# A decoder block on eight cores: first projection units in turns of two input pieces, and other orders for loads, recurrence, gate products and end

### Which function is being tuned?

```python
n1 = rmsnorm(x, norm1_w)                      # x: 1 x 1024 x 1024
h = n1 @ w_in
dn_qkv, dn_a, dn_b, dn_gate, sb_qkv, gate_logits = split(h)
dq, dk, dv = split(silu(causal_dwconv(dn_qkv, dn_conv_w)), 3)      # 8 heads of 128
beta = sigmoid(dn_b);  g = -exp(A_log) * softplus(dn_a + dt_bias)
o_dn = gated_delta_rule(l2norm(dq), l2norm(dk), dv, g, beta)       # S = 0 at the first chunk
#   S_t = exp(g_t) S_{t-1} + beta_t k_t (v_t - exp(g_t) S_{t-1}^T k_t)^T,  o_t = S_t^T q_t
o_dn = rmsnorm(o_dn, dn_norm_w) * silu(dn_gate)
o_sb = stick_breaking_attention(sq, sk, sv)
mixed = sigmoid(gA) * (o_dn @ w_proj_dn) + sigmoid(gB) * (o_sb @ w_proj_sb)
x = x + mixed @ w_out
u = causal_dwconv(rmsnorm(x, norm2_w) @ ffn_w_up, ffn_conv_w);  gate, up = split(u, 2)
x = x + (silu(gate) * up) @ ffn_w_down        # 2816 wide
return rmsnorm(x, norm_f_w)
```

### Which lines change?

Seven things are changed at once. The order of the first units becomes keys and values in turns of two input pieces in half 0; the value weights are loaded and split after piece 1 instead of piece 3 or 5. Beta's sigmoid moves ahead of the other decay tables, the own-query sigmoid ahead of the second value half, and TensorE waits for `eglast` instead of `beta`. The convolution slots of the keys move. The recurrence leaves out what is done with the zero state in chunk 0. One more gate load and the first gate product move into the first block; in the second, the ring's first loads and three small loads come later. The output projection's first unit waits for each piece of `mix`, and its sums of squares stand between the products. In the end the residual is added before the last down product, and that product, the squares and the final scaling go by halves.

```diff
-CONV_START[DN_K, 0] += 3
+CONV_START[DN_K, 0] += 4
+CONV_START[DN_K, 1] += 2
...
-                            if half == 0 and k == 3:
+                            if half == 0 and k == 1:
                                 load_unit(sp, DN_V)
...
-                    for U, half in FIRST_ORDER:
-                        if half == 0:
-                            pe.wait_ge(hi_split, hi_made(U))
-                            pe.wait_ge(*lo_made(U))
...
+                    for k in range(0, KB, 2):
+                        for U in (DN_K, DN_V):
+                            if k == 0:
+                                pe.wait_ge(hi_split, hi_made(U))
+                                pe.wait_ge(*lo_made(U))
+                            first_parts(U, 0, (k, k + 1))
+                    first_parts(DN_K, 1, range(KB))
+                    sum_squares(1, 1)
+                    pe.wait_ge(tab_dve, TAB_DVE["wab"])
+                    ab_products(0)
+                    ab_products(1)
+                    token_factors(1)
+                    first_parts(DN_V, 1, range(KB))
...
-                        if i == 5:
+                        if i == 1:
                             split_hi(act, DN_V)
...
                     split_hi(act, 3)
-                    for half in (0, 1):
-                        conv_sig(act, 0, DN_V, half)
+                    conv_sig(act, 0, DN_V, 0)
+                    act.activation(tab[:, :, BETA, :], ab[:, HEADS:, :], ACT.Sigmoid).then_inc(tab_act, 1)
                     q_sig(act, 0)
+                    conv_sig(act, 0, DN_V, 1)
                     g_sig(act, 0)
                     decays()
...
-                    v.wait_ge(tab_act, TAB_ACT["beta"])
+                    v.wait_ge(tab_act, TAB_ACT["eg"])
...
-            if part == 0:
-                pe.wait_ge(delta_vec, step(h, D_DVE, f"s{n - 1}" if n else "s_init"))
+            if part == 0 and n:
+                pe.wait_ge(delta_vec, step(h, D_DVE, f"s{n - 1}"))
                 pe.matmul(dbank[1][:, chunk(0)], ck[:, chunk(n)], S[:, :], start=True,
                           stop=True).then_inc(delta_products, 1)
...
-                    for g in range(OWN_RING):
+                    for g in range(OWN_RING + 1):
                         load_own(sp, FIRST_GATE + g)
...
+                    pe.wait_ge(gemm_read, 2 * BIG_UNITS * HEADS - 1)
+                    own_products(pe, FIRST_GATE, OWN, n1_own)
...
-                    for m in range(KB):
-                        if m == 0:
-                            pe.wait_ge(mixed, KB)
-                        tail_unit(OUT + m, mix)
+                    for k in range(KB):
+                        pe.wait_ge(mixed, k + 1)
+                        tail_unit(OUT, mix, [k])
...
-                        if f == DOWN_LAG:
-                            residual()
+                    residual()
+                    last_down()
...
-                    for i in (0, 1):
-                        v.scalar_tensor_tensor(out=x2[:, halves(i)], in0=dbank[i], scalar=rstdf, in1=nfw[:, halves(i)],
-                                               op0=ALU.mult, op1=ALU.mult).then_inc(finals, 1)
+                    v.scalar_tensor_tensor(out=x2[:, halves(1)], in0=dbank[1], scalar=rstdf, in1=nfw[:, halves(1)],
+                                           op0=ALU.mult, op1=ALU.mult).then_inc(finals[1], 1)
```

More of the change, by code:

```diff
@@ L97, in delta_steps @@
     for n in range(8):
-        pe += [f"ks{n}", f"vn{n}", f"ds{n}"]
-        dve += ["s_init"] * (n == 0) + [f"r{n}"] + [f"s{n}"] * (n < 7)
+        pe += [f"ks{n}"] * (n > 0) + [f"vn{n}", f"ds{n}"]
+        dve += [f"r{n}"] * (n > 0) + [f"s{n}"] * (n < 7)
         act += [f"vn{n}"]
@@ L113 @@
 TAB_DVE = numbered(["wab", "ab", "y", "neg", "negabs", "softplus", "step", "G", "left", "nbeg"])
-TAB_ACT = numbered(["exp", "ea", "ln", "eg", "egl", "eglast", "beta"])
+TAB_ACT = numbered(["exp", "ea", "ln", "beta", "eg", "egl", "eglast"])
 SILUS = numbered(["v0", "v1", "k0", "k1", "q", "g"])
 CONVS = numbered([f"{name}{j}" for name in ("v", "k") for j in range(DN_TAPS)])
-FIRST_SILUS = numbered(["k0", "k1", "v0", "v1", "q", "g"])
+FIRST_SILUS = numbered(["k0", "k1", "v0", "q", "v1", "g"])
 FIRST_CONVS = numbered([f"{name}{j}" for name in ("k", "v") for j in range(DN_TAPS)])
@@ L316, in splits_at @@
             return made
-        LOW_SLOT = {SB_K: LEVEL_SLOT, DN_V: HALF_DONE[DN_V, 1] + 1, DN_K: CHUNK_SLOT + 14, SB_V: HALF_DONE[SB_V, 1] + 1}
+        LOW_SLOT = {SB_K: LEVEL_SLOT, DN_V: HALF_DONE[DN_V, 1] + 1, DN_K: CONV_START[DN_K, 1] + 5, SB_V: HALF_DONE[SB_V, 1] + 1}
         def low_splits_at(h, t):
@@ L634, in pe_delta @@
             if part == 1:
-                pe.wait_ge(delta_vec, step(h, D_DVE, f"r{n}"))
                 if n == 0:
+                    pe.wait_ge(delta_vec, step(h, D_DVE, f"Y{LEVELS - 1}"))
                     pe.wait_ge(delta_act, step(h, D_ACT, f"K{LEVELS - 1}"))
-                pe.matmul(dbank[1][:, chunk(1)], Y[:, chunk(n)], rr[:, :], start=True,
+                else:
+                    pe.wait_ge(delta_vec, step(h, D_DVE, f"r{n}"))
+                pe.matmul(dbank[1][:, chunk(1)], Y[:, chunk(n)], rr[:, :] if n else vb[:, chunk(0)], start=True,
                           stop=True).then_inc(delta_products, 1)
@@ L829, in vec_delta @@
             n, part = chunk_at(t)
-            if part == 0:
-                if n == 0:
-                    v.memset(S[:, :], 0.0).then_inc(delta_vec, 1)
+            if part == 0 and n:
                 v.wait_ge(delta_products, step(h, D_PE, f"ks{n}"))
@@ L837, in vec_delta @@
                 v.wait_ge(delta_products, step(h, D_PE, f"ds{n}"))
-                v.scalar_tensor_tensor(out=S[:, :], in0=S[:, :], scalar=col(EGLAST, n),
-                                       in1=dbank[1][:, chunk(2)], op0=ALU.mult, op1=ALU.add).then_inc(delta_vec, 1)
+                if n == 0:
+                    v.tensor_copy(S[:, :], dbank[1][:, chunk(2)]).then_inc(delta_vec, 1)
+                else:
+                    v.scalar_tensor_tensor(out=S[:, :], in0=S[:, :], scalar=col(EGLAST, n),
+                                           in1=dbank[1][:, chunk(2)], op0=ALU.mult, op1=ALU.add).then_inc(delta_vec, 1)
             if t == NORM_SLOT + 1:
@@ L990, in build @@
         LAST_SLOTS = HALF_DONE[SB_K, 1] + 1
+        FRAME_STEPS = KB
         def first_slots(h):
@@ L1137, in _ @@
                     split_lo(pool, 2)
-                    for half in (0, 1):
-                        conv_silu(pool, 0, DN_V, half)
+                    conv_silu(pool, 0, DN_V, 0)
+                    q_silu(pool, 0)
+                    conv_silu(pool, 0, DN_V, 1)
+                    g_silu(pool, 0)
                     split_lo(pool, 3)
-                    q_silu(pool, 0)
-                    g_silu(pool, 0)
                     split_lo(pool, 4)
@@ L1183, in ab_products, with first_parts @@
                         mm.then_inc(ab_sum, 1)
-                    SUMS_AFTER = {(DN_V, 0, 2): (0, 0), (DN_V, 0, 7): (0, 1), (DN_K, 1, 7): (1, 0)}
+                    SUMS_AFTER = {(DN_V, 0, 5): (0, 0), (DN_V, 0, 7): (0, 1), (DN_K, 1, 7): (1, 0)}
                     FACTORS_AFTER = (DN_K, 1, 6)
-                    for U, half in FIRST_ORDER:
-                        if half == 0:
-                            pe.wait_ge(hi_split, hi_made(U))
-                            pe.wait_ge(*lo_made(U))
[L1191 to L1197, removed]
+                    def first_parts(U, half, ks):
+                        for k in ks:
                             pe.wait_ge(n_lo, KB * half + k + 1)
@@ L1222, in _ @@
                     pe.wait_ge(tab_dve, TAB_DVE["nbeg"])
-                    pe.wait_ge(tab_act, TAB_ACT["beta"])
+                    pe.wait_ge(tab_act, TAB_ACT["eglast"])
                     for h in range(HEADS):
@@ L1284, in decays @@
                                        ACT.Exp).then_inc(tab_act, 1)
-                        act.activation(tab[:, :, BETA, :], ab[:, HEADS:, :], ACT.Sigmoid).then_inc(tab_act, 1)
                     for half in (0, 1):
@@ L1299, in _ @@
                         for t in range(first_slots(h)):
+                            act_delta(act, h, t)
                             act_attn(act, h, t)
-                            act_delta(act, h, t)
                             if h < HEADS - 1:
@@ L1436, in build @@
             x2 = carve(D)
-            sumf, rstdf = carve(1), carve(1)
+            sumf, rstdf, biasf = carve(2), carve(1), carve(1)
+            x2_sq = n2[:, :, :].rearrange("p k c -> p (k c)")
             n2w = sb("n2w", [P, KB], F32, tail_ctx)
@@ L1443, in build @@
             d_lo = w_lo + [sb("d_lo2", [P, KB, P], F32R, tail_ctx)]
-            down_bank = psum[:, 6:8, :].rearrange("p b n -> p (b n)")
             taps = sb("taps", [P, 2 * FB, FFN_TAPS], F32, tail_ctx)
@@ L1465, in build @@
             down_done, sum_done = sem("down_done"), sem("sum_done")
-            finals, stored = sem("finals"), sem("stored")
```

(76 more changed lines are left out.)

### Where does the old version spend its time?

The page is one execution under the profiler, slowest core; times in us unless marked ns, Lnnn a source line. Parts: engine busy times, 40 slices in busy tenths (PEclk is TensorE's granted clock), DMA queues, the critical chain, the costliest instruction groups (busy, mean ns, idle before and its releaser), DMA issues. The chain is left out here.

```text
span 864.8 us, 14805 instructions; the slowest of 8 cores (859.6 to 864.8 us)
## 1 busy us (share of the span) xinstructions
PE 835.4 (97%) x5672; PEld 709.4 (82%) x5672; DVE 562.6 (65%) x1307; ACT 374.6 (43%) x894; POOL 259.7 (30%) x219
## 2 busy tenths in 40 slices
PE   6998999999999999999999999999978999999997
PEld 5787878887887788788878877887878899999996
DVE  5772875678386747847783876578353523588886
ACT  7547333643644283445437343733543320333233
POOL 8041332142223313320431332142201100255553
PEclk9998999999999999999999999999998999999999
DMA  8431220030104003000401030030047638799992
GB/s 249 147 99 49 50 73 26 24 102 22 50 1 122 25 26 97 27 25 25 122 1 50 23 100 25 26 98 1 1 112 233 196 126 278 261 305 311 326 318 96
DMA packets 21845, 91.85 MB, mean 106 GB/s; under 512 B 3088, under 2 KB 4368, under 8 KB 16016
## 3 DMA queue, kind: packets, MB, share of 16 engines
q1 hardware_dynamic: 21776, 90.92, 33.2%
HBM read 90.38 MB, written 0.52 MB: 105 GB/s over the span
## 5 line engine op out<-in xcount | busy, mean ns | idle before, releaser
L355 PE MATMUL psum<-n_hi,w_hi 128*128 128x512 f32 x512 | 227.8, 445 | 5.7 <-DVE n_lo L1314 3.7
L355 PE MATMUL psum<-n_hi,w_lo 128*128 128x512 f32 x512 | 203.3, 397 | 0.0
L355 PE MATMUL psum<-n_lo,w_hi 128*128 128x512 f32 x512 | 202.9, 396 | 0.0
L355 PEld LDWEIGHTS psum<-n_hi,w_lo 128*128 128x128 f32 x512 | 96.8, 189 | 23.2
L355 PEld LDWEIGHTS psum<-n_hi,w_hi 128*128 128x128 f32 x512 | 97.9, 191 | 19.3 <-DVE n_lo L1314 6.7
L355 PEld LDWEIGHTS psum<-n_lo,w_hi 128*128 128x128 f32 x512 | 98.1, 192 | 10.4
L860 POOL TENSOR_TENSOR scratch<-scratch,level_mask 128x512 f32<-128x512 f32 x32 | 41.5, 1298 | 205.0 <-DVE scratch L766 101.9
L304 POOL TENSOR_TENSOR w_lo<-w_raw,w_hi 128x1024 fp32r<-128x1024 f32 x30 | 71.9, 2396 | 79.3 <-ACT w_hi L298 79.3
L337 PE MATMUL psum<-n_own,wo 128*128 128x130 f32 (+1 forms) x640 | 81.9, 282 | 6.2 <-DMA wo<-w_own 4.3
L337 PEld LDWEIGHTS psum<-n_own,wo 128*128 128x128 f32 x640 | 78.5, 197 | 7.9 <-DMA wo<-w_own 4.6
L1547 PEld LDWEIGHTS psum<-scratch,ring 128*128 128x128 f32 x704 | 81.8, 190 | 2.0 <-issue 0.4
(11 more groups left out here) (277 smaller groups left out, 1524.8 us busy)
## 6 DMA issues: line engine op xcount, KB each, us to landing
ring<-w_tail SPq DMA_DIRECT2D x45, 1024.0 KB, 7.0
wo<-w_own SPq DMA_DIRECT2D x40, 512.0 KB, 7.6
w_raw<-w_frame SPq DMA_DIRECT2D x32, 512.0 KB, 3.7
scratch<-x_t SPq DMA_DIRECT2D x16, 256.0 KB, 9.5
x_own<-x_t SPq DMA_DIRECT2D x1, 520.0 KB, 14.4
nfw<-norm_f SPq DMA_DIRECT2D x1, 512.0 KB, 4.2
out<-scratch SPq DMA_DIRECT2D x2, 256.0 KB, 2.1
taps<-ffn_conv SPq DMA_DIRECT2D x1, 66.0 KB, 4.8
```

Source lines behind the costliest of these rows:

```text
L355: mm = pe.matmul(frame_bank(U, half), w[U % 2][:, k, :], a[:, k, halves(half)], start=(k == 0 and j == 0), stop=(k == KB - 1 and j == 2))
```

### How fast was the old version?

| | |
|---|---|
| runs before | 867.2 us median (866.85 to 931.86) |
| profiled execution, slowest core | 864.8 us |
| busy PE, PEld, DVE, ACT, POOL | 835.4, 709.4, 562.6, 374.6, 259.7 us |
| PE busy from 0 to 21.6 us | 14.85 us, granted clock 0.94 |
| PE busy from 65 to 87 us | 18.60 of 22 us, clock 0.84 |
| PE busy from 200 to 400 us | 198.60 of 200 us, clock 1.00 |
| PE busy from 630 to 670 us | 33.09 of 40 us, clock 0.92 and 0.91 |
| PE busy from 855 to 865 us | 3.38 us |

### What happened to the run time?

Run time went down by 2.4%.

The changed kernel takes 847.2 us (median of 5 runs, 845.55 to 909.84) against 867.2 us before. The ratio is 0.976, with a 95% interval from 0.974 to 0.978: faster; the medians differ by 20.0 us. The experiments ran later on two chips where in most executions some pairs of cores had a granted clock of 0.96 and the kernel before took 886 and 887 us; they are therefore compared by stretches, as medians over the cores with a mean clock of at least 0.985.

The account below looks back on a forecast made before the run. TensorE sets the pace, busy 835.4 of 864.8 us, so gains come from holes and the slower clock after them. Six terms sum to 22.5 us, taken as 21.5 for losses to next waits: 845.7 us, range 841 to 852.

Parts of the forecast that it names:

- Start: Start of the kernel: with values beside keys each input piece feeds twice the work, shortening split-input waits; net 4 us.
- stand about 2 us for the value weights: Start of the kernel: value weights now come first, so TensorE waits about 2 us for them, within the net 4 us.
- Into the first head: Entry to the first head: decay tables ready before TensorE arrives, so wait and clock loss go; 6.4 us.
- Recurrence: Eight heads: one product of about 0.23 us less in each, 1.9 us, and about 1 us of remainder waits.
- Into the last head: Entry to the last head: gate-weight waits of 4.3 us, other idle and slow matmuls shrink; 6 us.
- The other idle of about 2 us: Entry to the last head: TensorE idle of about 2 us besides the gate-weight waits, listed towards the 6 us.
- Output projection: Output projection after the merge: a gain of 1.2 us, given without further detail.
- End: End of the kernel: idle filled by the residual, final work partly on ScalarE, half the squares ahead; 2 us.
- the 0.8 us expected ahead of the last down product: End of the kernel: 0.8 us of TensorE idle would be filled by the residual.
- the 1.2 us expected behind the last matmul: Kernel's tail: half of 1.41 us now on ScalarE, and half of the 1.03 us of squares moved ahead.

### Why was the prediction right in its time and wrong in several of its terms?

The kernel went from 867.2 to 847.2 us; 845.7 was forecast, from six terms. No single part explains it: TensorE was busy for 97% of the span, and the change closed holes at six places. The two largest gains are the order of the decay tables (6.1 us, shown by putting that order back alone) and the slots of the key convolutions (5.3 us in seven heads, 4.6 of them in six, shown in the same way). Four of the six terms were off, by 0.8 to over 2 us, two up and two down, and largely cancelled: that the total came so close is in part luck.

**Start, forecast 4 us: about right.** TensorE waited for split input in pieces while keys alone used each piece. In turns with the values, each piece feeds six matmuls instead of three. In the profiled executions the decay products came 2.8 us earlier, 3.8 counted from the first product. With the old start put back alone, they began at 37.2 us, against 32.2 to 33.8 in six kernels with the new one. The forecast had TensorE stand about 2 us for the value weights; it stood 0.5 to 1.5 us on six of the eight cores. On the two others it began late instead, at 10.7 and 10.8 us. The clock loss at the start did not go: on six cores some 5 to 13 of the first matmuls ran at 0.43 us a step, the lower of the two clock levels.

**Into the first head, forecast 6.4 us, got 6.1: right in its size** (its three parts add up to 6.6: a wait of 4.1 us, 0.9 us on eight transposes and 0.2 us on each of eight matmuls). With the old order put back alone, TensorE waited 4.1 us for the tables, head 0 began 3.9 us later behind the decay products and then took 2.3 us more, as its first matmuls ran at the lower level: eight transposes took 1.97 us instead of 1.09. The forecast named only two table loads and a sigmoid. The rows show that the chain began earlier, with 4.0 us in which ScalarE waited for GpSimd, which made a low split of 2.4 us before the small product that ScalarE needed; how much of the 6.1 us is owed to moving that split, and how much to the earlier sigmoid, no run took apart. The table loads took 1.28 us each. The Trainium skill, "ScalarE: Activation LUTs", section "What ACT_TABLE_LOAD costs", gives about 1283 ns for one; the trace agrees.

**Recurrence, forecast 2.9 us, and this was the step that failed.** It said: a product of 0.23 us less in each of eight heads, and about 1 us of the waits for the remainder. The six middle heads alone gained 4.8 us (469.9 to 465.0), and the first one about 0.9 (3.2 in all, less the 2.3 of the clock). With the work on the zero state put back alone they lost only 0.2 us: a new wait of 0.26 us per head, for the copy of the first state, had taken the product's place. With the convolution slots back alone they took 469.6 us instead of 465.0, and with ScalarE's old order alone 468.0. The forecast had priced the slots by the waits that the profile books, 2.6 us in all. But here only half of a late result was booked as a wait. The piece of one chunk from the product of keys and state to the product with the remainder took 1.77 us instead of 1.14, of which 0.37 was booked; part of the rest is that each of these two products lasted 0.49 us instead of 0.39. ScalarE's order was not in the sum at all. The gains do not add: the order is worth 2.9 us with the new slots, and with the old ones the order and the zero state together are worth 0.3 (469.9 against 469.6).

**Into the last head, forecast 6 us, got 3.7.** With the old entry put back alone the stretch from head 7 to the merge grew by 3.2 us. The waits for gate weights fell from 3.8 to 5.5 us on each core to 0.7 to 2.1 on seven cores; on core 2, the slowest, they fell only from 4.2 to 3.9. The other idle of about 2 us, which the forecast counted as saved, was not: the waits of 1.3 and 0.7 us at the old block change are gone, but the first gate product now stands ahead of the block change, so VectorE reaches the eviction of the last keys only behind that product and the block change, and TensorE waits 1.8 us for it on every core. The forecast was read from the core with the largest loss: that core alone gained 6.0 us in the stretch (78.4 to 72.4), the others between 0.7 and 4.8. The cover for the weights worked; what failed is the size, read from one core, and the idle that only changed its place.

**Output projection, forecast 1.2 us, got 2.0** (0.9 by starting on the first piece of `mix`, 1.1 by the sums of squares between the products). Nothing else was changed on TensorE in these stretches, and they measured 14.3 and 16.7 us in all seven kernels with the change, against 15.2 and 17.7 before; no run took them apart.

**End, forecast 2 us, got 1.0.** Of the 0.8 us expected ahead of the last down product, the residual gave 1.1: its transposes had taken 1.9 us early in the MLP, and at their new place they lengthened the way from the last up to the last down product by only 0.8 us (3.84 to 4.60), as they filled the wait of 0.8 us that stood there. Another 0.4 us came from a part that the forecast did not have. Before, a table load of 1.28 us stood ahead of the norm's factor, and TensorE waited for that factor in the MLP's second unit; with the load ahead of the merge the wait is gone. Against this stood a loss that the forecast did not have either: five of the eight cores wait 0.2 to 1.6 us for tail weights early in the MLP, where none did before, and the MLP from its third unit on takes 93.0 to 95.0 us by core instead of 93.0 on all, 0.75 more in the median. All seven kernels with the change show such waits on some core, also the one with the old order of the gate and ring loads, so that order alone is not their cause; the cause stays open.

Of the 1.2 us expected behind the last matmul, 0.2 came. The rows there show a wait of 0.25 us for a one-column bias computed on VectorE, a second accumulator read of 0.19, a hop of 0.29 us ahead of ScalarE's final scaling, and both output stores issued one after the other from 842.39 where the first used to be issued while the second half was computed. That these hops ate the gain is read from the trace, not tested.

### What carries over to other kernels?

When one engine is full, price a reordering by the distance between two of its own instructions in rounds with and without the delay, not by the waits that the profile books: here 2.6 us of booked waits stood for 5.3 us of time. Put the short link of a recurrence ahead of long independent work in the queue of every helper engine (VectorE and ScalarE both), and expect the second fix to pay only after the first: here it was worth 2.9 us behind the first, and without it 0.3 us together with the zero state. Work that is left out of a dependency chain gains nothing where another link of the chain is then waited for in its place. And read a wait that hangs on loads on every core, not on the slowest alone.

### What did the runs show of the hardware?

The medians of stretches of 77 to 470 us that hang on no load repeated within 0.1 us between kernels and chips on cores with full clock, which made 0.2 us in 465 readable.

After a wait of 4.1 us 512-column matmuls of one unit started 0.43 us apart before they came at 0.23 us again, in the kernel before and in the one with the old order of the tables, seven of them on core 5 before; after the new wait of 1.8 us in the last head the matmuls of core 5 did not slow down (64 in 7.75 us, granted clock 1.00 from 622 to 631 us). The Trainium skill, "TensorE: Matmul & The Clock Gate", section "Wait — 56ns, not 53.3ns?", gives 426.7 ns from start to start at 512 columns for the lower level, which agrees, and 215.7 ns for the upper one. Here it is 0.233 us, 8% more, in these matmuls that change weights each time; for this kernel the measured figure counts.
